# Hybrid encoder block on eight cores: epsilon in the logarithm, Newton last, one fp32 suffix sum

## The chip, the cores and the metric

The kernel runs on the 8 cores of one Trainium2 chip. Each core computes 256 of the 2048 frames and there is no traffic between cores. The metric is the device time in microseconds of the slowest core. A core has TensorE (matmul and the load of its weights), VectorE, ScalarE, GpSimd and SyncE, which issues the DMAs here; each runs its own instructions in order and waits on semaphores.

## What is computed

The block is one layer of a hybrid encoder. After an RMS norm one projection gives two groups of heads: sliding-window attention with sinks, and gated linear attention (GLA). Both are normed, concatenated, projected and added to the stream; a SwiGLU feed-forward layer with its own norm and a last norm follow. The parts that the change touches:

```python
def rms_norm(x, g):
    y = xf * lax.rsqrt(jnp.mean(xf * xf, axis=-1, keepdims=True) + NORM_EPS)
    return (y * g.astype(jnp.float32)).astype(x.dtype)
...
log_a = jax.nn.log_sigmoid((z_g @ w_gla_gate[l]).astype(f32) + b_gla_gate[l].astype(f32)) / GLA_GATE_TAU
...
G = jnp.cumsum(log_a...reshape(B, nc, CHUNK, GLA_HEADS, GLA_DK), axis=2)
G_tot = G[:, :, -1]
k_dec = kc * jnp.exp(G_tot[:, :, None] - G)
dS = jnp.einsum('bnthk,bnthv->nbhkv', k_dec, vc)
```

The state of the linear attention runs through all earlier chunks. exp(G_tot - G) is the exponential of a suffix sum of the log gates; the kernel takes it as a matmul with a triangular matrix.

## The kernel before, in words

Every product that needs accuracy is made of three fp32r matmuls: high times high, low times high and high times low, where the high part is a copy of a tile in the type fp32r and the low part is the rest. ScalarE makes the high part, VectorE the low one (lines L871 and L873 for weights, L898 for feature-major tiles, L912 for token-major tiles).

Stages, by time in the profile: until about 64 us the projections of the core's own two tiles of 128 frames (A1 = k, v and the GLA query; Q; V); until 87 us window attention, between whose steps the projection R is woven; then the prefix loop until 180 us; until 232 us the GLA states, their norm and the output projection; then the feed-forward layer until 424 us, and a tail with the last norm.

The prefix loop has PRE = 15 steps, one for each tile of earlier frames that the core's state needs. Step j has n = j + 2. On TensorE it runs: the K/z projection of tile n (24 matmuls of 272 columns, L1318 to L1320) with the turn of z of tile n - 1 in its middle (L1430), the gate product of tile n - 1 (L1436), the suffix sum of tile n - 2 (L1459, L1460), and from j = 3 on twelve matmuls of 512 columns that add the outer products of tile j - 3 (L1476 to L1478). On ScalarE: the evacuation of K/z (L562) with the row's 1/rms as scale, three functions of the gate (L570 to L574), the exponential of the suffix sum (L581), the squares of a tile that comes later (L534), a high part (L554), the root as exp(-0.5 ln) (L540, L542) and another high part (L525). On VectorE: the parts of z (L921, L924), the log gate (L939), its first row with the carried sum (L950), the log gate's high and low parts (L952, L954), the epsilon (L904), the decayed key and its parts (L965, L970, L972), the Newton step of the root (L884, L886, L888), the copy of the turned z (L931), and two low parts (L898, L912). In steps 8, 10 and 12 ScalarE and VectorE also split one weight unit; in step 7 VectorE multiplies the gate of r.

The order on every engine is written out by hand in scalar(), vector() and tensor(); sync() issues the loads in a fixed order, each behind the semaphore of what frees its buffer. A wait of TensorE on the turned z is a wait for VectorE to come to L931 in its own order.

The norm of the GLA output (gla_norm on ScalarE, gla_root on VectorE), that of h (h_root) and the last one go from ScalarE's squares to VectorE for the mean and epsilon, back to ScalarE for the root, and to VectorE for the Newton step.

## Time and profile before

| | |
|---|---|
| median of 3 runs | 431.93 us (431.08 to 433.65) |
| the profiled execution | 432.59 us |
| its slowest core, first to last instruction | 430.8 us (core 0; the others 424.4 to 430.7) |
| TensorE matmul busy | 403.8 us, 94% |
| VectorE busy | 289.5 us, 67% |
| ScalarE busy | 264.7 us, 61% |
| DMA | 73.04 MB, mean 170 GB/s |

The profile is of one execution on its slowest core. Times are microseconds from the start of the span unless marked ns; PE is TensorE's matmul, PEld its weight load, DVE is VectorE, ACT ScalarE. A line L12 is line 12 of the kernel. Matmuls overlap in the records, so the distance from one start to the next tells what a matmul costs the engine, and the recorded length doesn't. An fp32 matmul that isn't a transpose is recorded as two matmuls.

### The profile page before, as it was taken

To read this page: it belongs to the slowest core of one execution; us is meant where nothing else is said; L and a number is where in the kernel's file an instruction comes from. 1 tells how busy PE (TensorE), PEld (TensorE's weight loads), DVE (VectorE), ACT (ScalarE), POOL (GpSimd) and SP (SyncE) were. 2 spreads that over 40 slices of the span, in tenths; PEclk is the share of its full clock that TensorE was granted. 3 is DMA by queue.
4 is the path that set the end of the run, shared out by engine and by line. 5 is a ranking of instruction groups with operands and counts; after the bars stand their busy time and mean duration, and the time that the engine had idled before them with its cause. 6 is when DMAs were issued, how large, how long until landed. Compare 5 with 4: busy or idle time off the path is not lost.

```text
span 430.8 us, 6101 instructions; the slowest of 8 cores (424.4 to 430.8 us)
## 1 busy us (share of the span) xinstructions
PE 403.8 (94%) x2131; PEld 336.0 (78%) x2131; DVE 289.5 (67%) x622; ACT 264.7 (61%) x524; POOL 0.4 (0%) x5
## 2 busy tenths in 40 slices
PE   3999988997999999999899999999999999999993
PEld 2687776796979888878678888888888899888882
DVE  2667956578999999997658675565655565654324
ACT  4688448887988888665344975647464644633213
POOL 0000000000000000000000000000000000000000
PEclk9999998998999999999979999999999999999997
DMA  7897293057546555116714386636464575585002
GB/s 199 255 306 246 60 306 122 2 197 245 188 122 229 187 172 181 49 35 217 238 50 139 98 281 221 223 124 210 139 214 161 154 285 183 199 253 193 4 0 97
DMA packets 21454, 73.04 MB, mean 170 GB/s; under 512 B 2384, under 2 KB 2864, under 8 KB 21424
## 3 DMA queue, kind: packets, MB, share of 16 engines
q1 hardware_dynamic: 21424, 72.66, 51.3%
q8 instruction: 17, 0.28, 0.3%
q14 instruction: 13, 0.11, 0.1%
HBM read 71.60 MB, written 1.05 MB: 169 GB/s over the span
## 4 chain that ended last, share of the span: by engine, by line
PE 65%; DVE 20%; DMA 6%; ACT 4%; issue 3%; SPq 1%; DVEq 0%; ACTq 0%
PE bank L1685 10%; PE bank L1684 10%; PE bank L1683 10%; DMA raw<-w_in 5%; PE bank L1742 5%; PE bank L1741 5%; PE bank L1740 5%; DVE p_lo L898 3%; DVE wl L873 2%; DVE x_lo L912 2%; PE bank L1347 2%; PE bank L1350 2%; PE bank L1349 2%; PE bank L1580 2%; PE bank L1476 1%
## 5 line engine op out<-in xcount | busy, mean ns | idle before, releaser
L873 DVE SCALAR_TENSOR_TENSOR wl<-raw,gains,wh 128x512 fp32r<-128x512 f32 (+2 forms) x143 | 98.4, 747 | 36.5 <-ACT wh L507 36.4
L507 ACT ACTIVATE wh<-raw,gains 128x512 fp32r<-128x512 f32 (+2 forms) x143 | 91.9, 715 | 19.5 <-DMA raw<-w_in 10.7
L1683 PE MATMUL bank<-wh,ht_hi 128*128 128x512 f32 (+1 forms) x192 | 72.7, 378 | 0.0
L1685 PE MATMUL bank<-wl,ht_hi 128*128 128x512 f32 (+1 forms) x192 | 72.3, 376 | 0.0
L1684 PE MATMUL bank<-wh,ht_lo 128*128 128x512 f32 (+1 forms) x192 | 72.2, 376 | 0.0
L1685 PEld LDWEIGHTS bank<-wl,ht_hi 128*128 128x128 f32 x192 | 36.2, 189 | 7.0
L1683 PEld LDWEIGHTS bank<-wh,ht_hi 128*128 128x128 f32 x192 | 36.2, 189 | 6.9
L1684 PEld LDWEIGHTS bank<-wh,ht_lo 128*128 128x128 f32 x192 | 36.2, 189 | 6.9
L871 DVE TENSOR_TENSOR wl<-raw,wh 128x1024 fp32r<-128x1024 f32 x22 | 26.6, 1223 | 21.7 <-ACT wh L505 21.5
L1347 PE MATMUL bank<-wh,x_hi 128*128 128x512 f32 (+1 forms) x72 | 30.1, 418 | 8.4 <-DVE wl L873 8.2
L1318 PE MATMUL bank<-kz_hi,p_hi 128*128 128x272 f32 x120 | 36.4, 303 | 0.1
L505 ACT ACTIVATE wh<-raw 128x1024 fp32r<-128x1024 f32 x22 | 22.8, 1058 | 21.6 <-PE bank L1742 17.2
L1320 PE MATMUL bank<-kz_hi,p_lo 128*128 128x272 f32 x120 | 35.3, 294 | 0.0
L1319 PE MATMUL bank<-kz_lo,p_hi 128*128 128x272 f32 x120 | 35.1, 293 | 0.0
L1740 PE MATMUL bank<-wh,a_hi 128*128 128x512 f32 x88 | 34.8, 396 | 0.0
L1742 PE MATMUL bank<-wl,a_hi 128*128 128x512 f32 x88 | 34.8, 395 | 0.0
L1741 PE MATMUL bank<-wh,a_lo 128*128 128x512 f32 x88 | 34.8, 395 | 0.0
L1350 PE MATMUL bank<-wl,x_hi 128*128 128x512 f32 (+1 forms) x72 | 28.9, 402 | 0.0
L1349 PE MATMUL bank<-wh,x_lo 128*128 128x512 f32 (+1 forms) x72 | 28.8, 400 | 0.0
L821 ACT ACTIVATE a_hi<-bank 128x512 fp32r<-128x512 f32 (+1 forms) x12 | 6.1, 560 | 32.8 <-PE bank L1696 32.8
L1347 PEld LDWEIGHTS bank<-wh,x_hi 128*128 128x128 f32 x72 | 14.4, 200 | 13.4 <-DVE wl L873 10.8
L1476 PE MATMUL bank<-x_hi,kd_hi 128*128 128x512 f32 (+1 forms) x60 | 23.9, 398 | 0.9 <-DVE stat L1015 0.9
(224 smaller groups left out, 771.7 us busy)
## 6 DMA issues: line engine op xcount, KB each, us to landing
raw<-w_gu SPq DMA_DIRECT2D x44, 512.0 KB, 4.4
raw<-w_down SPq DMA_DIRECT2D x22, 512.0 KB, 4.2
raw<-w_in SPq DMA_DIRECT2D x19, 512.0 KB, 7.6
raw_f<-pre_feat SPq DMA_DIRECT2D x16, 512.0 KB, 3.9
raw_t<-pre_tok SPq DMA_DIRECT2D x16, 512.0 KB, 4.3
raw<-w_out SPq DMA_DIRECT2D x8, 512.0 KB, 5.0
raw<-w_kz SPq DMA_DIRECT2D x4, 272.0 KB, 2.7
raw_f<-own_feat SPq DMA_DIRECT2D x4, 256.0 KB, 6.3
```

The costliest lines, as they stand in the source:

```text
L507: e = act.activation(hi[:, o:o + w], raw[n % RAW_SLOTS][:, o:o + w], ACT.Copy, scale=g)
L873: e = dve.scalar_tensor_tensor(out=lo[:, c], in0=raw[n % RAW_SLOTS][:, c], scalar=g, in1=hi[:, c].bitcast(F32), op0=ALU.mult, op1=ALU.subt ...
L1318: pe.matmul(out, hi, w_hi, start=start, stop=False)
L1347: pe.matmul(bank[:, 0:width], hi, w_hi, start=k == 0, stop=False)
L1349: pe.matmul(bank[:, 0:width], lo, w_hi, start=False, stop=False)
L1350: e = pe.matmul(bank[:, 0:width], hi, w_lo, start=False, stop=k == KT - 1)
L1683: pe.matmul(bank[:, 0:w], hi, w_hi, start=k == 0, stop=False)
L1684: pe.matmul(bank[:, 0:w], lo, w_hi, start=False, stop=False)
L1685: e = pe.matmul(bank[:, 0:w], hi, w_lo, start=False, stop=k == KT - 1)
L1740: pe.matmul(out, hi, w_hi, start=k == 0, stop=False)
L1741: pe.matmul(out, lo, w_hi, start=False, stop=False)
L1742: return pe.matmul(out, hi, w_lo, start=False, stop=k == HT - 1)
```

## The change

Four things are changed. The epsilon of a norm, which VectorE added to the mean square, becomes a bias tile of ScalarE's logarithm; the mean square is kept double so that ScalarE doesn't wait for the Newton step, and the Newton step adds the epsilon itself. In the last norm one half's sum and the epsilon are the bias and the other half's sum is the input. The evacuation of K/z no longer multiplies by 1/rms and no longer waits for it; VectorE multiplies when it takes the parts of z and of the decayed key. The Newton step comes last in VectorE's loop step, and the clamp of r (sigmoid_0) ahead of the loop. The suffix sums take the log gate and the triangular matrix in plain fp32 in one matmul, without high and low parts.

```diff
         def prep_root(pi):
-            act.wait_ge(x_v_ok, pi + 1)
-            if pi:
-                act.wait_ge(x_newton, 3 * pi)
-            act.activation(x_y, x_v, ACT.Ln).then_inc(x_ln, 1)
+            act.wait_ge(x_sq, pi + 1)
+            if pi == 0:
+                act.wait_ge(eps_ok, 1)
+            act.activation(x_y[pi % 2], x_ms[pi % 2], ACT.Ln, bias=eps).then_inc(x_ln, 1)
             act.wait_ge(x_ln, pi + 1)
-            act.activation(x_y, x_y, ACT.Exp, scale=-0.5).then_inc(x_y_ok, 1)
+            act.activation(x_y[pi % 2], x_y[pi % 2], ACT.Exp, scale=-0.5).then_inc(x_y_ok, 1)
...
         def evac_kz(n):
             act.wait_ge(kz_mm, n + 1)
-            act.wait_ge(x_newton, 3 * (n + 1 if n < TILES else n + 2))
             if n >= 3:
                 act.wait_ge(kd_ok, n - 2)
                 act.wait_ge(z_lo_ok, n - 2)
-            act.activation(k_n[n % 3][:, :], kz_bank(n)[:, 0:KZW], ACT.Copy, scale=r_of(n)).then_inc(kz_ev, 1)
+            act.activation(k_n[n % 3][:, :], kz_bank(n)[:, 0:KZW], ACT.Copy).then_inc(kz_ev, 1)
...
             e.then_inc(o_sq, 1)
-            act.wait_ge(g_v_ok, t + 1)
-            act.activation(g_y[t], g_v[t], ACT.Ln).then_inc(g_ln, 1)
+            act.wait_ge(o_sq, t + 1)
+            act.activation(g_y[t], g_ms[t], ACT.Ln, bias=eps).then_inc(g_ln, 1)
...
             i = TILES + t
-            act.wait_ge(h_v_ok, i + 1)
-            act.activation(h_y[i], h_v[i], ACT.Ln).then_inc(h_ln, 1)
+            act.wait_ge(y_sq, 2 * t + 2)
+            act.wait_ge(h_v_ok, t + 1)
+            act.activation(h_y[i], y_ss[t][:, 1:2], ACT.Ln, bias=h_v[i]).then_inc(h_ln, 1)
...
-        def newton(v, y, w, out, done, base):
-
-            dve.tensor_tensor(w, y, y, ALU.mult).then_inc(done, 1)
+        def newton(ms, rest, y, w, out, done, base):
+
+            dve.scalar_tensor_tensor(out=w, in0=y, scalar=-0.5, in1=y, op0=ALU.mult, op1=ALU.mult).then_inc(done, 1)
             dve.wait_ge(done, base + 1)
-            dve.scalar_tensor_tensor(out=w, in0=w, scalar=-0.5, in1=v, op0=ALU.mult, op1=ALU.mult).then_inc(done, 1)
+            dve.scalar_tensor_tensor(out=w, in0=ms, scalar=rest, in1=w, op0=ALU.add, op1=ALU.mult).then_inc(done, 1)
             dve.wait_ge(done, base + 2)
...
-        def prep_mean(pi):
-            dve.wait_ge(x_sq, pi + 1)
+        def prep_newton(pi):
+            dve.wait_ge(x_y_ok, pi + 1)
             if pi:
                 dve.wait_ge(x_newton, 3 * pi)
-            dve.tensor_scalar(x_v, x_ms, EPS, None, ALU.add).then_inc(x_v_ok, 1)
-
-        def prep_newton(pi):
-            dve.wait_ge(x_y_ok, pi + 1)
-            newton(x_v, x_y, x_w, r_x[:, pi:pi + 1], x_newton, 3 * pi)
+            newton(x_ms[pi % 2], EPS, x_y[pi % 2], x_w, r_x[:, pi:pi + 1], x_newton, 3 * pi)
...
         def parts_z(n):
 
             dve.wait_ge(kz_ev, n + 1)
+            dve.wait_ge(x_newton, 3 * (n + 1 if n < TILES else n + 2))
             if n >= 2:
                 dve.wait_ge(zt_mm, n - 1)
             b, z = z_s[n % 2], k_n[n % 3][:, KEYW:KZW]
-            dve.tensor_copy(b[:, :].rearrange("p (a c) -> p a c", a=2)[:, :, 0:RANK].bitcast(F32R),
-                            z.unsqueeze(1).broadcast_to([P, 2, RANK])).then_inc(z_hi_ok, 1)
+            dve.tensor_scalar(b[:, :].rearrange("p (a c) -> p a c", a=2)[:, :, 0:RANK].bitcast(F32R),
+                              z.unsqueeze(1).broadcast_to([P, 2, RANK]), r_of(n), None, ALU.mult).then_inc(z_hi_ok, 1)
             dve.wait_ge(z_hi_ok, n + 1)
-            dve.tensor_tensor(b[:, Z_LO:Z_LO + RANK].bitcast(F32R), z, b[:, Z_HI:Z_HI + RANK],
-                              ALU.subtract).then_inc(z_lo_ok, 1)
+            dve.scalar_tensor_tensor(out=b[:, Z_LO:Z_LO + RANK].bitcast(F32R), in0=z, scalar=r_of(n),
+                                     in1=b[:, Z_HI:Z_HI + RANK], op0=ALU.mult, op1=ALU.subtract).then_inc(z_lo_ok, 1)
...
-                dve.wait_ge(carry_ok, n - TILES + 1)
-            dve.tensor_copy(la_hi[i][:, :], la[i][:, :]).then_inc(la_hi_ok, 1)
-            dve.wait_ge(la_hi_ok, n + 1)
-            dve.tensor_tensor(la_lo[i][:, :], la[i][:, :], la_hi[i][:, :].bitcast(F32), ALU.subtract).then_inc(la_lo_ok, 1)
...
-                dve.tensor_tensor(kdec_own[n][:, :], k, u[n % 2][:, :], ALU.mult).then_inc(kd_ok, 1)
+                dve.scalar_tensor_tensor(out=kdec_own[n][:, :], in0=k, scalar=r_of(n), in1=u[n % 2][:, :], op0=ALU.mult,
+                                         op1=ALU.mult).then_inc(kd_ok, 1)
...
-            dve.tensor_copy(kd_hi[j % 2][:, :], k).then_inc(kd_hi_ok, 1)
+            dve.tensor_scalar(kd_hi[j % 2][:, :], k, r_of(n), None, ALU.mult).then_inc(kd_hi_ok, 1)
             dve.wait_ge(kd_hi_ok, 2 * j + 2)
-            dve.tensor_tensor(kd_lo[j % 2][:, :], k, kd_hi[j % 2][:, :].bitcast(F32),
-                              ALU.subtract).then_inc(kd_ok, 1)
+            dve.scalar_tensor_tensor(out=kd_lo[j % 2][:, :], in0=k, scalar=r_of(n), in1=kd_hi[j % 2][:, :].bitcast(F32),
+                                     op0=ALU.mult, op1=ALU.subtract).then_inc(kd_ok, 1)
...
-        dve.tensor_copy(later_chunk_r, later_chunk)
-        dve.tensor_copy(sums_r[:, P:2 * P], later)
-        dve.tensor_copy(sums_r[:, 2 * P:3 * P], later_old).then_inc(sums_r_ok, 1)
...
-        prep_mean(TILES + 2)
-
-
-        extra = {1: lambda: (sigmoid_0(0), sigmoid_0(1)), 2: att_mean, 4: att_scale, 7: sigmoid_2}
...
-                if j + 1 < PRE:
-                    prep_mean(n + 2)
             if j >= 2:
                 decayed_k(n - 2)
-            if j + 1 < PRE:
-                prep_newton(n + 2)
...
             tok_lo(j)
+            if j + 1 < PRE:
+                prep_newton(n + 2)
...
+                if half:
+                    dve.wait_ge(y_sq, 2 * t + 1)
+                    dve.tensor_scalar(h_v[i], y_ss[t][:, 0:1], EPS, None, ALU.add).then_inc(h_v_ok, 1)
...
-                pe.wait_ge(la_lo_ok, n + 1)
-                pe.matmul(SUF[:, 0:KEYW], later_chunk_r, la_hi[i][:, :], start=True, stop=False)
-                pe.matmul(SUF[:, 0:KEYW], later_chunk_r, la_lo[i][:, :], start=False, stop=True)
+                pe.wait_ge(la_ok, n + 1)
                 pe.wait_ge(cst_in, 16 * CONSTS)
+                pe.matmul(SUF[:, 0:KEYW], later_chunk, la[i][:, :], start=True, stop=True)
...
-            pe.wait_ge(la_lo_ok, n + 1)
-            rows, sums = (OLD, later_old_r) if n == NT - 1 else (slice(0, P), later_r)
-            pe.matmul(SUF[:, 0:KEYW], sums[rows, :], la_hi[i][rows, :], start=True, stop=False)
-            pe.matmul(SUF[:, 0:KEYW], sums[rows, :], la_lo[i][rows, :], start=False, stop=True).then_inc(suf_mm, 1)
+            pe.wait_ge(la_ok, n + 1)
+            pe.wait_ge(carry_ok, n - TILES + 1)
+            rows, sums = (OLD, later_old) if n == NT - 1 else (slice(0, P), later)
+            pe.matmul(SUF[:, 0:KEYW], sums[rows, :], la[i][rows, :], start=True, stop=True).then_inc(suf_mm, 1)
```

## Rows read from the trace of the kernel before

**Rows 1.** By stage: us, busy PE, PEld, DVE, ACT, POOL (xinstructions), PEclk, DMA share, GB/s.

```profile
87.00:106.00 19.00, 15.68 (x109) 14.83 (x108) 15.44 (x44) 15.21 (x34) 0.00 (x0) 0.91 0.66 232
122.10:180.00 57.90, 54.57 (x346) 49.31 (x345) 55.17 (x148) 48.85 (x101) 0.00 (x0) 1.00 0.48 165
180.00:203.00 23.00, 22.98 (x137) 17.97 (x136) 18.89 (x38) 14.64 (x27) 0.00 (x0) 1.00 0.32 112
203.00:232.00 29.00, 26.74 (x161) 21.96 (x160) 18.49 (x42) 14.28 (x36) 0.00 (x0) 0.88 0.38 114
```

**Rows 2.** Waits of TensorE: engine line <- releaser: us in total, times, longest us.

```profile
PE bank L1436 <- DVE z_t L931: 3.3, 5, 0.9
...
PE bank L1430 <- DVE u L939: 2.5, 2, 2.0
```

**Rows 3.** Timeline of TensorE, loop: start us, us, engine line op [idle before].

```profile
106.20 0.47 PE L1476 MATMUL bank<-x_hi,kd_hi 128*128 128x512 f32 x1 [0.86 <-DVE stat L1015]
...
155.91 0.28 PE L1318 MATMUL bank<-kz_hi,p_hi 128*128 128x272 f32 x1
...
159.17 0.28 PE L1459 MATMUL bank<-la_hi,sums_r 128*128 128x256 f32 x1
...
159.41 0.40 PE L1476 MATMUL bank<-x_hi,kd_hi 128*128 128x512 f32 x1
...
162.17 0.28 PE L1318 MATMUL bank<-kz_hi,p_hi 128*128 128x272 f32 x1
...
179.88 0.40 PE L1476 MATMUL bank<-x_hi,kd_hi 128*128 128x512 f32 x1
```

**Rows 4.** Timeline of VectorE, one short loop step.

```profile
149.08 0.42 DVE L939 SCALAR_TENSOR_TENSOR u<-bank,u 128x256 f32<-128x256 f32 x1
...
149.97 0.29 DVE L952 CAST la_hi<-u 128x256 fp32r<-128x256 f32 x1
...
150.71 0.48 DVE L965 SCALAR_TENSOR_TENSOR k_n<-k_n,stat,u 128x256 f32<-128x256 f32 x1
...
155.12 0.42 DVE L939 SCALAR_TENSOR_TENSOR u<-bank,u 128x256 f32<-128x256 f32 x1
```

**Rows 5.** Groups by line, VectorE: xcount | busy us, mean ns | idle before.

```profile
L965 DVE SCALAR_TENSOR_TENSOR k_n<-k_n,stat,u 128x256 f32<-128x256 f32 x15 | 7.2, 477 | 0.0
...
L972 DVE TENSOR_TENSOR kd_lo<-k_n,kd_hi 128x256 fp32r<-128x256 f32 x15 | 6.4, 425 | 0.5
```

**Rows 6.** Timeline of TensorE, end of window attention: fp32 matmuls and their neighbours.

```profile
84.68 0.70 PE L1416 MATMUL bank<-v_m,pt 64*128 64x256 f32 x2
85.31 1.10 PE L1420 MATMUL bank<-kv,pt 128*128 128x64 f32 x8
86.22 0.36 PE L1448 MATMUL bank<-la_hi,sums_r 128*128 128x256 f32 x1
...
86.54 0.50 PE L1452 MATMUL bank<-cst,u 128*128 128x2 f32 x4
86.90 0.37 PE L1318 MATMUL bank<-kz_hi,p_hi 128*128 128x272 f32 x1
87.11 0.29 PE L1319 MATMUL bank<-kz_lo,p_hi 128*128 128x272 f32 x1
```

**Rows 7.** Groups by line, ScalarE.

```profile
L570 ACT ACTIVATE u<-bank 128x256 f32<-128x256 f32 x17 | 6.4, 376 | 1.8 <-PE bank L1436 1.4
...
L590 ACT ACTIVATE s<-bank,stat 128x144 f32<-128x144 f32 x16 | 5.8, 375 | 2.9 <-DVE stat L990 2.9
```

**Rows 8.** Timeline of ScalarE and VectorE, third loop step.

```profile
99.27 0.49 ACT L562 ACTIVATE k_n<-bank,stat 128x272 f32<-128x272 f32 x1 [0.67 <-DVE stat L888]
...
101.22 0.42 DVE L939 SCALAR_TENSOR_TENSOR u<-bank,u 128x256 f32<-128x256 f32 x1
```

**Rows 9.** Timeline of VectorE, start of the loop.

```profile
90.73 0.18 DVE L921 CAST z_s<-k_n 128x32 fp32r<-128x32 f32 x1 [0.96 <-ACT k_n L562]
```

**Rows 10.** Timeline of ScalarE, norm of the GLA output.

```profile
215.21 0.20 ACT L782 ACTIVATE stat<-stat 128x4 f32<-128x4 f32 x1 [0.24 <-DVE stat L1203]
```

More of the change, by code:

```diff
@@ L142, in program @@
     g_in, g_mix, g_ffn = (gains[:, KT * i:KT * i + KT] for i in range(3))
-    sums_r = sbuf("sums_r", [P, 3 * P], F32R)
-    later_chunk_r, later_r, later_old_r = (sums_r[:, i * P:(i + 1) * P] for i in range(3))
     nsnk = sbuf("nsnk", [P, HEADS])
@@ L148, in program @@
     r_x = stat[:, 0:NR]
-    x_ms, x_v, x_y, x_w = (stat[:, 20 + i:21 + i] for i in range(4))
+    x_w, eps = stat[:, NR:NR + 1], stat[:, NR + 1:NR + 2]
+    x_ms, x_y = [stat[:, 20 + i:21 + i] for i in range(2)], [stat[:, 22 + i:23 + i] for i in range(2)]
     neg_m = [stat[:, 24 + 8 * t:32 + 8 * t] for t in range(TILES)]
@@ L156, in program @@
     stat2 = sbuf("stat2", [P, 80])
-    g_ss, g_v, g_y, g_w, g_r = ([stat2[:, 8 * i + 4 * t:8 * i + 4 * t + 4] for t in range(TILES)] for i in range(5))
-    h_ss, h_v, h_y, h_w, h_r = ([stat2[:, 40 + 4 * i + t:41 + 4 * i + t] for t in range(2 * TILES)] for i in range(5))
+    g_ms, g_y, g_w, g_r = ([stat2[:, 8 * i + 4 * t:8 * i + 4 * t + 4] for t in range(TILES)] for i in range(4))
+    h_ms, h_v, h_y, h_w, h_r = ([stat2[:, 40 + 4 * i + t:41 + 4 * i + t] for t in range(2 * TILES)] for i in range(5))
     decay = [stat2[:, 60 + 4 * t:64 + 4 * t] for t in range(TILES)]
@@ L212, in program @@
     gate_raw = u[0][0:Z_STACK, :]
-    la_hi = [sbuf1(f"la_hi{i}", [P, KEYW], F32R) for i in range(2)]
-    la_lo = [sbuf1(f"la_lo{i}", [P, KEYW], F32R) for i in range(2)]
     with ExitStack() as early:
@@ L286, in program @@
     ds_mm, st_ok, o_mm, o_sq = sem("ds_mm"), sem("st_ok"), sem("o_mm"), sem("o_sq")
-    g_v_ok, g_ln, g_y_ok, g_newton, gla_ok = (sem(n) for n in ("g_v_ok", "g_ln", "g_y_ok", "g_newton", "gla_ok"))
+    g_ln, g_y_ok, g_newton, gla_ok = (sem(n) for n in ("g_ln", "g_y_ok", "g_newton", "gla_ok"))
     mt_mm, mt_hi_ok, mt_lo_ok = sem("mt_mm"), sem("mt_hi_ok"), sem("mt_lo_ok")
@@ L608, in att_squares @@
             act.wait_ge(att_ok, t + 1)
[L609 removed]
+            act.wait_ge(x_sq, TILES + 2)
             for c in range(2):
@@ L797, in h_root @@
             if i:
-                act.wait_ge(h_v_ok, i)
+                act.wait_ge(h_sq, i)
             else:
-                act.wait_ge(g_v_ok, TILES)
+                act.wait_ge(o_sq, TILES)
             act.activation(squares2[:, :], h[i][:, :], ACT.Square, scale=D ** -0.5,
-                           accum_out=h_ss[i]).then_inc(h_sq, 1)
-            act.wait_ge(h_v_ok, i + 1)
-            act.activation(h_y[i], h_v[i], ACT.Ln).then_inc(h_ln, 1)
+                           accum_out=h_ms[i]).then_inc(h_sq, 1)
+            act.wait_ge(h_sq, i + 1)
+            act.activation(h_y[i], h_ms[i], ACT.Ln, bias=eps).then_inc(h_ln, 1)
             act.wait_ge(h_ln, i + 1)
@@ L844, in scalar @@
                 act.wait_ge(y_sum, 2 * t + half + 1)
-                act.wait_ge(h_v_ok, TILES + t)
+                if t or half:
+                    act.wait_ge(y_sq, 2 * t + half)
+                else:
+                    act.wait_ge(h_sq, TILES)
                 act.activation(squares2[:, 512 * half:512 * half + 512], h[t][:, 512 * half:512 * half + 512], ACT.Square,
@@ L1044, in vector @@
         e.then_inc(init, 1)
+        dve.memset(eps, EPS).then_inc(eps_ok, 1)
         prep_lo_half(0, 0)
@@ L1132, in vector @@
         prep_lo(TILES + 2)
-        prep_mean(TILES + 2)
-        extra = {1: lambda: (sigmoid_0(0), sigmoid_0(1)), 2: att_mean, 4: att_scale, 7: sigmoid_2}
+        for t in range(TILES):
+            sigmoid_0(t)
+        extra = {2: att_mean, 4: att_scale, 7: sigmoid_2}
         for j in range(PRE):
@@ L1201, in gla_root @@
         def gla_root(t):
-            dve.wait_ge(o_sq, t + 1)
-            dve.tensor_scalar(g_v[t], g_ss[t], 1.0 / DV, EPS, ALU.mult, ALU.add).then_inc(g_v_ok, 1)
             dve.wait_ge(g_y_ok, t + 1)
-            newton(g_v[t], g_y[t], g_w[t], g_r[t], g_newton, 3 * t)
+            newton(g_ms[t], EPS, g_y[t], g_w[t], g_r[t], g_newton, 3 * t)
         def gla_scale(t):
@@ L1233, in h_root @@
         def h_root(i):
-            dve.wait_ge(h_sq, i + 1)
-            dve.tensor_scalar(h_v[i], h_ss[i], EPS, None, ALU.add).then_inc(h_v_ok, 1)
             dve.wait_ge(h_y_ok, i + 1)
-            newton(h_v[i], h_y[i], h_w[i], h_r[i], h_newton, 3 * i)
+            newton(h_ms[i], EPS, h_y[i], h_w[i], h_r[i], h_newton, 3 * i)
         def turn_h(t):
```

32 lines of the change are left out of this document (13 added, 19 removed).

## The prediction, made before the changed kernel was run

> **What bounds the kernel now.** I read the table by stage first, then TensorE's waits, then single steps of the prefix loop on three engines. The stage table [rows 1] shows TensorE busy for 54.57 of 57.90 us in the prefix loop at a granted clock of 1.00, with VectorE at 55.17 and ScalarE at 48.85: two engines near full, one close behind. From 232 us on nothing but TensorE is late, so the edits in those stages (the norm of h) cost and gain nothing. The waits of TensorE [rows 2] name VectorE twice in this kernel's middle: 3.3 us in five pieces for the turned z (L931), and 2.5 us in two pieces for the log gate (L939). These are all that a lighter VectorE can win there, apart from what pieces under the limit of the view add.
>
> TensorE's own length of a step comes from a step in which it never waits: the first matmul of one K/z projection starts at 155.91 and of the next at 162.17 [rows 3], so 6.26 us. From the first outer product (106.20) to that of the last loop step (179.88) [rows 3] it takes 73.68 us for 11 steps, 6.70 each. So 11 x 0.44 = 4.8 us of the loop are not TensorE's own work; they are VectorE's lateness. In a short VectorE step one log gate follows the other after 155.12 - 149.08 = 6.04 us [rows 4]; the steps in which it also splits 1024 columns of weight (SPLIT_STEPS) or multiplies the gate are the long ones, and the mean of both can't be over the 6.70.
>
> **The change, part by part.**
>
> *VectorE in the loop.* Gone are the cast and the subtraction that split the log gate and the epsilon add: from the log gate at 149.08 the decayed key (L965) starts at 150.71 [rows 4]. Without L952, L954 and L904 it can start where the cast of L952 does now, at 149.97 [rows 4], or 0.04 sooner, as it needn't wait for the carry's end; 0.78 us are saved. Added are four pointer scalars per step, two on the decayed key and two on z. L972, a subtraction of 256 columns, takes 425 ns, L965 with a second operation and a pointer scalar 477 [rows 5], so +0.05 each; I take it as fixed and use it for all four, +0.21. Net -0.78 + 0.21 = -0.57 us per step: a short step 5.5 us, the mean at most 6.70 - 0.57 = 6.1. The Newton step moves behind the token subtraction and so the turned z comes earlier still. That is enough to take away the 3.3 us of [rows 2], each piece of which is at most 0.9.
>
> *TensorE in the loop.* It doesn't stay there. Each suffix sum is two fp32r matmuls of 256 columns now, 159.17 to 159.41 [rows 3], 0.24 us for both. It becomes one fp32 matmul. No fp32 matmul of 128 rows and 256 columns is in the trace. The nearest is L1416, fp32, 64 rows by 256 columns, which is recorded as two matmuls and holds the engine from 84.68 to 85.31 [rows 6], 0.63 us. After an fp32 matmul the first fp32r one is long: 86.90 to 87.11 = 0.21 [rows 6] against 0.12, half of the pair's 0.24, so 0.09 more. Going in costs nothing: the pair L1448, L1449 between two fp32 matmuls takes 86.22 to 86.54 = 0.32 [rows 6], which is 0.24 + 0.08. So an upper reading is 0.63 + 0.09 = 0.72 us. L1416 changes the tile height too, which may be in its 0.63; from eight recorded fp32 matmuls of 64 columns in 85.31 to 86.22 (0.11 each [rows 6]) plus 192 columns at half rate (0.16) I get 0.27 per pass, 0.54 for two and 0.63 with the aftermath. I take 0.68. Bounds: 0.24 below (as cheap as the two fp32r) and 1.05 above (the 0.70 us that both records of L1416 last to their end [rows 6], and half as much again for twice the height). So a step of TensorE is 6.26 - 0.24 + 0.68 = 6.70 us, by accident the mean of now. VectorE (6.1) and ScalarE (48.85 of 57.90 us busy [rows 1]) no longer delay it. **Loop: 11 x (6.70 - 6.70) = 0.** The gain on VectorE is paid back on TensorE. The Trainium skill (FP8 and Floating Point Precision, TensorE Precision Notes) says that true fp32 takes four passes through the array. By that rule a suffix is an estimated 256 x 4 / 2.4 GHz = 0.43 us, under my value; this is the cheap rival below.
>
> *ScalarE in the loop.* The evacuation of K/z (L562) loses its pointer scale and its wait for Newton; Ln gains a bias tile. With a bias tile, exp of 144 columns from PSUM takes 375 ns, Abs of 256 without one 376 [rows 7]: 112 columns at 1.2 GHz are an estimated 0.09 us, so a bias tile costs about +0.09, and the lost pointer scale gives about as much back. Nil. The skill (ScalarE: Activation LUTs, What ACT_TABLE_LOAD costs) puts each pointer operand at about 93 ns; the two rows agree, and the sum doesn't change. What matters is the wait: see next.
>
> *The first loop steps.* Here ScalarE and VectorE wait for each other, TensorE for both. ScalarE's evacuation at 99.27 waited 0.67 us for the Newton step; the log gate follows at 101.22 [rows 8] and the turn of z only after that; the first outer product waits until 106.20 behind the chain log gate, high and low part, turned z, prepared tile, decayed key, Newton, fold mean (L1015) [rows 3]. In the new order ScalarE can evacuate right behind its root. It would be 0.8 us earlier, less about 0.55 us by which TensorE now comes later from the two suffix sums in front of the loop (each 0.60 against 86.54 - 86.22 = 0.32 [rows 6], no aftermath as fp32 follows). So evacuation 99.0, and three Scalar operations later, by the distance of [rows 8], the log gate at about 100.7. From there the chain to 106.20 is 4.98 us long now; the split (0.78 with the epsilon add) and the Newton step (three instructions, an estimated 0.5) are gone, two pointer scalars come (0.1): 4.98 - 0.78 - 0.5 + 0.1 = 3.8, and some 0.2 for the turn of z, which VectorE then waits for: about 104.7. **First outer product: 1.5 us earlier**, with the 0.55 us already in. Moving the clamp of r (sigmoid_0, 0.76 us) ahead of the loop costs nothing: VectorE waits 0.96 us for the evacuation at 90.73 [rows 9]. If that cover were gone it would be 0.76 us on the log gate.
>
> *Behind the loop.* Suffix sums of the last two tiles (the last with 32 rows) lie in a stretch where TensorE is busy 22.98 of 23.00 us [rows 1], so 2 x (0.68 - 0.24) = **+0.9 us**. What follows (outer products, the loads behind their semaphore, the states) moves with it.
>
> *GLA norm and tail.* ScalarE's Ln no longer goes over VectorE. In the norm of the first tile the root waits 0.24 us for L1203 [rows 10] and TensorE for the result, so -0.21 + 0.09 (bias tile) = -0.1. The tail has the same hop over VectorE; at the same 0.24 it is -0.24 + 0.09 + 0.05 (pointer scalar in the second Newton instruction) = -0.1. **-0.2 us.** The early stage up to 64 us ends on a load of w_in that is issued behind VectorE's split of the K/z weights, and no edit lies on the way to it: 0. The three casts of the masks and the split of gate 0 stand where VectorE waits for products: 0.
>
> **Sum:** -1.5 + 0 + 0.9 - 0.2 = -0.8 us on a profiled run of 432.59 us (span 430.8). The median of the three runs, 431.93, is 0.7 below it; I put the change on the median: 431.1 us.
>
> **Rivals.**
> *Cheap fp32.* The suffix costs 0.43 us: 256 columns in each of two passes at half of 2.4 GHz, weight loads hidden and no aftermath. Step 6.45; loop 11 x -0.25 = -2.75, behind it +0.4, in front 0.2 instead of 0.55 and so -1.8, and -0.2: -4.4, so 427.6. For it: L1416's 0.63 may carry the change of tile height. Against it: 0.11 us for only 64 columns in fp32. 15%.
> *Dear fp32 (slower).* TensorE becomes the bound and each suffix costs 0.9 to 1.05. It decides from 0.74 us on (15 sums or so, 0.06 over my value, use up the 0.8) and is over 0.5% slower from 0.89. At 1.05: loop 11 x 0.37 = +4.1, behind +1.6, front -0.8, -0.2: +4.7, 436.6; at 0.9, 434.3. For it: no full-height row of this kind, and the record of a pass is long. 18%.
> *The front gains nothing.* ScalarE's in-order queue (token cast, squares, tile cast) is late next, so the first outer product stays at 106.2: 0.7 us over before, 432.6. For it: ScalarE is 15.21 of 19.00 us busy from 87 to 106 [rows 1]. 12%.
> *Clock.* Between 203 and 232 us the granted clock is 0.88 [rows 1]: 29 x 0.12 = 3.5 us of full clock are missing, part of it in waiting. The half clock comes with TensorE's waits for the states and for the GLA norm; if the shorter norm and a loop without waits keep it up, about half of that, 1.7 us, comes on top: 429.4. 10%.
> *Forecast,* fp32 between 0.6 and 0.78: 45%.
>
> **How the numbers follow.** About 0.5% (2.2 us) is what a measurement can tell from no change. Over that faster are the cheap rival and the clock rival: 0.25. Slower: 0.18. Within: 0.57. The suffix cost is used some fifteen times, so +-0.1 us of it are +-1.5 us; with half of each outer rival taken in, the range is 427.8 to 434.2.
>
> **What would show it.** The suffix line of the new kernel: start to next start, one pass and two; right at 0.60 to 0.78. The starts of outer products in the loop, 6.6 to 6.8 us apart and even, with steps of both kinds alike. No wait of TensorE for the turned z. First outer product 1 to 2 us earlier against the first suffix sum. VectorE's busy time lower by 15 steps x 0.57 and what the own tiles had, about 9 us; ScalarE's Ln of the prefix without waits. The forecast is wrong if TensorE still waits for VectorE in the loop (then the step isn't TensorE's), or if the suffix is under 0.5 or over 0.85 us.

## The result, and the profile after

| | before | after |
|---|---|---|
| device time, median | 432.79 us (431.08 to 435.04) | 426.41 us (426.36 to 427.88) |
| profiled execution, slowest core's span | 430.8 us | 424.5 us |
| mean span of the eight cores | 427.4 us | 422.0 us |
| last fp32 matmul of the attention to first outer product | 21.52 | 19.40 |
| 11 loop steps, first outer product to that of the last step | 73.68 on three cores, 75.3 on five | 72.12 on all |
| to the first of the last two tiles' outer products | 13.44 | 13.70 |
| GLA product to the last turned tile before the feed-forward | 9.33 on six cores, 10.90 and 10.20 on two | 9.20 on all |
| that turned tile to TensorE's last matmul | 199.80 | 199.80 (200.25 on one core) |

The ratio is 0.988 (95% interval 0.985 to 0.991): 1.2% faster, where 431.1 us was forecast. In a later comparison the same kernel gave 0.986 (0.983 to 0.988). In some executions, whatever the kernel, some cores run at a lower granted clock (0.81 to 0.95) and take some per cent longer; medians here are of all executions, ratios of the others alone. The rows below the spans are distances between fixed events of TensorE, taken from each core's timeline. They repeat to 0.1 us or better from core to core, while the time in front of them differs by up to 6 us, so they tell more than the times do. The mean core is 5.4 us faster; the slowest gained 6.3, and the two slowest of before (cores 0 and 4) are the two with 10.90 and 10.20 in the table. The four middle rows give -2.12, -2.56 (72.12 against a mean of 74.68), +0.26 and -0.44, so -4.9 of it; the rest lies in stretches that differ from core to core.

The table by stage of the changed kernel, core 2; its rows answer to [rows 1] (us, busy PE, PEld, DVE, ACT, POOL, PEclk, DMA share, GB/s):

```profile
87.00:106.00 19.00, 16.65 (x117) 15.32 (x117) 16.11 (x39) 17.38 (x39) 0.00 (x0) 1.00 0.81 248
122.10:180.00 57.90, 57.78 (x354) 51.94 (x353) 52.51 (x125) 48.47 (x101) 0.00 (x0) 1.00 0.47 158
180.00:203.00 23.00, 23.00 (x148) 18.54 (x147) 18.71 (x28) 14.05 (x24) 0.00 (x0) 1.00 0.45 149
203.00:232.00 29.00, 26.61 (x159) 21.23 (x159) 20.03 (x46) 13.89 (x37) 0.00 (x0) 1.00 0.46 140
```

TensorE is now busy for 57.78 of 57.90 us in the loop; the bound has gone from VectorE to TensorE in most steps, as forecast. The granted clock is 1.00 in all four stages on this core (core 5 has 0.93 from 180 to 203 us), where it was 0.91 in the first and 0.88 in the last on core 0 of before. The gain in the first was not forecast; that in the last was only a rival.

TensorE's waits, against [rows 2]; the waits for the turned z (L1424 is its reader now) are gone from the list, and those for the log gate have halved. Delays too short for the list remain: three steps in the row below take 7.08, 6.77 and 6.63 us.

```profile
PE bank L1418 <- DVE u L939: 1.3, 2, 0.8
...
PE bank L1462 <- DVE stat L1012: 1.0, 1, 1.0
```

TensorE's timeline, against [rows 3]: the first outer product, then two loop steps in a row (L1446 is the suffix sum):

```profile
103.61 0.48 PE L1462 MATMUL bank<-x_hi,kd_hi 128*128 128x512 f32 x1 [1.04 <-DVE stat L1012]
...
109.70 0.60 PE L1446 MATMUL bank<-u,cst 128*128 128x256 f32 x2
109.95 0.58 PE L1462 MATMUL bank<-x_hi,kd_hi 128*128 128x512 f32 x1
110.37 0.39 PE L1463 MATMUL bank<-x_lo,kd_hi 128*128 128x512 f32 x1
...
116.16 0.60 PE L1446 MATMUL bank<-u,cst 128*128 128x256 f32 x2
```

A step without a wait is 116.16 - 109.70 = 6.46 us, not 6.70. From the sum's start at 109.70 the second outer matmul begins 0.67 us later; a usual matmul of 512 columns takes 0.23 of that, so 0.44 is the sum's, in place of the pair's 0.24 [rows 3]. The whole row of steps, from outer product to outer product, is 6.34 6.46 7.08 6.45 6.45 6.77 6.63 6.45 6.46 6.45 6.59.

The same kernel where fp32 matmuls stand next to each other, against [rows 6]:

```profile
84.21 0.70 PE L1404 MATMUL bank<-v_m,pt 64*128 64x256 f32 x2
84.84 1.10 PE L1408 MATMUL bank<-kv,pt 128*128 128x64 f32 x8
85.78 0.65 PE L1436 MATMUL bank<-u,cst 128*128 128x256 f32 x2
86.27 0.50 PE L1438 MATMUL bank<-cst,u 128*128 128x2 f32 x4
```

The full-height sum of the own tile (L1436) holds the engine for 0.49 us, while the matmul of 64 rows, from which I priced it, still takes 0.63. The suffix sum of the last tile has only 32 rows. It stands behind the loop, in before on core 0 (first three lines) as a pair of fp32r matmuls, in the changed kernel on core 2 (last two) as one fp32 matmul:

```profile
189.91 0.38 PE L1459 MATMUL bank<-la_hi,sums_r 32*128 32x256 f32 x1
190.14 0.27 PE L1460 MATMUL bank<-la_lo,sums_r 32*128 32x256 f32 x1
190.34 0.50 PE L1580 MATMUL bank<-wh,mt_hi 128*128 128x512 f32 x1
...
185.84 0.69 PE L1446 MATMUL bank<-u,cst 32*128 32x256 f32 x2
186.47 0.50 PE L1566 MATMUL bank<-wh,mt_hi 128*128 128x512 f32 x1
```

The short pair takes 190.34 - 189.91 = 0.43 us, 0.19 more than a pair of full height; the short fp32 sum takes 186.47 - 185.84 = 0.63, as the one of 64 rows does, and 0.19 to 0.20 more than the sum of full height. The short tile costs the same in both number formats.

One short step of VectorE, against [rows 4]:

```profile
146.90 0.41 DVE L939 SCALAR_TENSOR_TENSOR u<-bank,u 128x256 f32<-128x256 f32 x1
...
147.69 0.47 DVE L962 SCALAR_TENSOR_TENSOR k_n<-k_n,stat,u 128x256 f32<-128x256 f32 x1
...
148.98 0.28 DVE L931 CAST z_t<-bank 96x128 fp32r<-96x128 f32 x1
...
152.51 0.42 DVE L939 SCALAR_TENSOR_TENSOR u<-bank,u 128x256 f32<-128x256 f32 x1
```

Log gate to log gate is 5.61 us (6.04 before; 5.5 forecast), and log gate to decayed key 0.79 (1.63 before). VectorE's busy time on the profiled core fell from 289.5 to 279.7 us (about 9 forecast). The groups by line for VectorE and ScalarE, against [rows 5] and [rows 7]:

```profile
L969 DVE SCALAR_TENSOR_TENSOR kd_lo<-k_n,stat,kd_hi 128x256 fp32r<-128x256 f32 x15 | 7.3, 484 | 0.5
...
L962 DVE SCALAR_TENSOR_TENSOR k_n<-k_n,stat,u 128x256 f32<-128x256 f32 x15 | 7.0, 467 | 0.2 <-ACT u L580 0.2
```

```profile
L561 ACT ACTIVATE k_n<-bank 128x272 f32<-128x272 f32 x17 | 6.5, 388 | 5.3 <-PE bank L1308 5.2
...
L540 ACT ACTIVATE stat<-stat 128x1 f32<-128x1 f32 x18 | 5.1, 284 | 0.2
```

The low part of the decayed key took 425 ns without the pointer scalar and takes 484 with it, +0.06.

### The profile page after: what moved, and what is told of

It is laid out like the page before. It is cut to its first block, busy times and chain, and to the rows that moved or that the text cites. A ratio compares the mean times of both kernels' runs of the same rounds, so it can differ in the third digit from the quotient of the medians.

```text
span 424.5 us, 6015 instructions; the slowest of 8 cores (419.3 to 424.5 us)
## 1 busy us (share of the span) xinstructions
PE 401.3 (95%) x2131; PEld 333.4 (79%) x2131; DVE 279.7 (66%) x564; ACT 264.2 (62%) x524; POOL 0.4 (0%) x5
## 4 chain that ended last, share of the span: by engine, by line
PE 71%; DVE 10%; DMA 9%; ACT 5%; issue 3%; SPq 1%; DVEq 0%; ACTq 0%
PE bank L1671 10%; PE bank L1670 10%; PE bank L1669 10%; DMA raw<-w_in 8%; PE bank L1727 5%; PE bank L1726 5%; PE bank L1728 5%; PE bank L1462 3%; PE bank L1464 3%; PE bank L1463 3%; DVE wl L876 2%; PE bank L1308 2%; PE bank L1306 2%; PE bank L1307 2%; ACT wh L504 2%
## 5 line engine op out<-in xcount | busy, mean ns | idle before, releaser
L1462 PE MATMUL bank<-x_hi,kd_hi 128*128 128x512 f32 (+1 forms) x60 | 26.1, 434 | 1.0 <-DVE stat L1012 1.0
```

## The experiments

Eleven runs, five groups. "Front" is the distance from the last fp32 matmul of the attention to the first outer product, "loop" that of the 11 steps behind it; both are given for every run, as they tell apart what the times alone don't.

**1. Which half brings it: the sums alone, or the norm edits alone**

```diff
 # sums_only: kernel before, with only this (no high and low parts of the log gate)
-pe.matmul(SUF[:, 0:KEYW], sums[rows, :], la_hi[i][rows, :], start=True, stop=False)
-pe.matmul(SUF[:, 0:KEYW], sums[rows, :], la_lo[i][rows, :], start=False, stop=True).then_inc(suf_mm, 1)
+pe.matmul(SUF[:, 0:KEYW], sums[rows, :], la[i][rows, :], start=True, stop=True).then_inc(suf_mm, 1)
```

> The kernel before with the plain fp32 suffix sums alone; norms, evacuation and Newton order stay. Theory (the sums carry the loop): VectorE's step loses 0.78 us and gains nothing, TensorE's step becomes 6.26 - 0.24 + 0.44 = 6.46 us, so first outer product to that of the last loop step takes 72.1 us as in the changed kernel (73.7 before, 75.3 with a half clock in it), no wait for the turned z; from the last attention step to the first outer product about 20.9 us (21.5 before, 19.4 after), since the evacuation still waits for Newton; time 427.5 to 428.5. Rival (the gain comes from taking the epsilon and Newton off ScalarE's way): loop 73 or more and 430.5 or over.

Measured: 428.96 us, ratio 0.995 (0.993 to 0.998); front 21.72, loop 71.04 on four cores and 72.6 on the other four. The sums alone shorten the loop by 2.64 us, 1.1 below what the theory had: all steps but one (6.64) are within 0.01 us of TensorE's own 6.46 or below it. The four cores at 72.6 have a first step of 7.9 (group 4). The front didn't get 0.6 us shorter, as expected; it became 0.2 longer, and 0.17 of that is the one own sum that stands in this segment (0.49 in place of 0.32 [rows 6]). The time is 0.5 us above the expected range.

```diff
 # split_sums: changed kernel with the sums of before. norms_only: the same, and the Newton step ahead of the turned z
+dve.tensor_copy(la_hi[i][:, :], la[i][:, :]).then_inc(la_hi_ok, 1)
+dve.tensor_tensor(la_lo[i][:, :], la[i][:, :], la_hi[i][:, :].bitcast(F32), ALU.subtract).then_inc(la_lo_ok, 1)
...
+pe.matmul(SUF[:, 0:KEYW], sums[rows, :], la_hi[i][rows, :], start=True, stop=False)
+pe.matmul(SUF[:, 0:KEYW], sums[rows, :], la_lo[i][rows, :], start=False, stop=True).then_inc(suf_mm, 1)
```

> The changed kernel with the suffix sums split into fp32r parts again. Theory: TensorE's own step is 6.26 again but VectorE's is 6.04 + 0.21 short and about 7.4 long, so the loop's 11 steps take 73.5 to 75 us with waits for the turned z, the front 20.2 us; 429 to 430.5. Rival (norm edits carry it): 426.4 to 427.3, loop at 72.

> The norm edits alone: epsilon as the logarithm's bias, the root on z and the decayed key by VectorE, the evacuation without a scale; the log gate is split in two and summed twice as before, and the Newton step keeps its old place. If the reading so far holds, the sums bring TensorE's shorter work and the front needs both halves: with the norm edits alone the first outer product comes about 20.5 us after the last fp32 matmul of the attention (21.52 before, 20.33 with the Newton step last), the loop stays at 73 to 75 us on cores without the half clock (VectorE has lost the epsilon add and got four pointer scalars), TensorE goes on waiting for the turned z (L1436) and the half clock in the step behind the first outer product stays on some cores (7.9 us instead of 6.3): some 430 to 431.5 us, no difference from before that can be measured. Rival: the norm edits are what brings the gain and the sums are only a shift of work from VectorE to TensorE; then the loop is even here, without a step of 7.9, the front is at 19.4 to 19.8 and the time at 426.5 to 428.

Measured for split_sums: 431.45 us, ratio 1.001 (0.998 to 1.004); front 20.33, loop 76.06 on three cores and 77.65 on five. For norms_only: 431.4 us, ratio 0.998 (0.996 to 1.000); front 20.76, loop 75.40 on five cores and 77.0 on three. So without the plain sums the change brings nothing that can be measured: what the front gains (1.19 and 0.76 us), the loop loses (2.4 and 1.7). For split_sums the loop came out 1.1 us above its range and the time 1 us; the rival, in which the norm edits carry the gain, fell. TensorE's waits in norms_only show where:

```profile
PE bank L1436 <- DVE z_t L936: 4.9, 5, 1.2
PE bank L1476 <- DVE stat L1021: 2.2, 1, 2.2
PE bank L1430 <- DVE u L944: 1.7, 2, 1.2
```

The wait for the turned z has grown from 3.3 to 4.9 us: the pointer scalars cost VectorE time and the split of the log gate is still there. The norm edits alone came out as expected, but for the loop, which was 0.4 us above its range.

**2. What a plain fp32 sum costs: each done twice**

```diff
+pe.matmul(SUF[:, 0:KEYW], sums[rows, :], la[i][rows, :], start=True, stop=True)
 pe.matmul(SUF[:, 0:KEYW], sums[rows, :], la[i][rows, :], start=True, stop=True).then_inc(suf_mm, 1)
```

> The changed kernel with every suffix sum of the loop computed twice into the same place (the second overwrites). Theory: TensorE is the bound and a plain fp32 sum of 256 columns costs it 0.43 us, so 11 steps take 72.1 + 4.7 = 76.8 us and the time rises by some 5.5 to 6.3 us, to 432.3. Rival (VectorE or ScalarE is still the bound, TensorE has slack): under 2 us more.

Measured: 429.96 us, ratio 0.999 (0.996 to 1.001); front 19.39, loop 75.84. Every step without a wait is 6.89 us instead of 6.46, so one sum costs 0.43. The loop grew by 3.7 us and not by the expected 4.7, and the time stayed below the expected 432.3, because steps that VectorE had delayed took up part of the second sum: the one of 7.08 is still 7.08, those of 6.77 and 6.63 are 6.89 now. TensorE's timeline shows it directly:

```profile
142.19 0.60 PE L1446 MATMUL bank<-u,cst 128*128 128x256 f32 x2
142.63 0.59 PE L1447 MATMUL bank<-u,cst 128*128 128x256 f32 x2
142.87 0.59 PE L1463 MATMUL bank<-x_hi,kd_hi 128*128 128x512 f32 x1
143.29 0.40 PE L1464 MATMUL bank<-x_lo,kd_hi 128*128 128x512 f32 x1
```

The next matmul begins 0.44 us after the first sum. After the second sum the fp32r matmul begins 0.24 us later and the one behind it another 0.42: the sum is recorded as two, its second pass shows only in the next start, and from sum to second outer matmul it is 0.66, as in the changed kernel. The aftermath of 0.09 that I had added is thus no cost of its own.

**3. Where the Newton step stands, and who multiplies**

```diff
 # newton_early: in the changed kernel, the Newton step back ahead of the turned z
+            if j + 1 < PRE:
+                prep_newton(n + 2)
             if j > FILL or j == 0:
                 turned_z(n)
...
             tok_lo(j)
-            if j + 1 < PRE:
-                prep_newton(n + 2)
```

> The changed kernel with the Newton step before the turned z again. Theory (TensorE bounds the loop, VectorE has slack): loop 72.1 to 72.6 us for 11 steps, front up to 0.5 us longer; 426.4 to 427.3. Rival (the move is what takes the wait for the turned z away): that wait returns at 0.3 to 0.5 us in the four long steps, and 428 or over.

Measured: 426.68 us, ratio 0.989 (0.983 to 0.994); front 20.27, loop 71.70. The late place gains 0.88 us in the front (up to 0.5 was expected) and costs 0.43 in the loop, where the theory saw no cost. The rival fell: of the wait for the turned z one piece of 0.2 us is left.

```diff
 # evac_waits: in the changed kernel, ScalarE scales and waits again, the Newton step stays last
+act.wait_ge(x_newton, 3 * (n + 1 if n < TILES else n + 2))
-act.activation(k_n[n % 3][:, :], kz_bank(n)[:, 0:KZW], ACT.Copy).then_inc(kz_ev, 1)
+act.activation(k_n[n % 3][:, :], kz_bank(n)[:, 0:KZW], ACT.Copy, scale=r_of(n)).then_inc(kz_ev, 1)
```

> The changed kernel with the K/z evacuation scaled by ScalarE again and waiting for the Newton step, which stays last in VectorE's step; no pointer scalars on VectorE. Theory (taking Newton out of ScalarE's way gives the front): from the last attention step to the first outer product 21 us or over instead of 19.4, and in the loop ScalarE and VectorE wait in a ring, 72.1 us or more; 428 or over. Rival (the front gain is from the epsilon and the sums): front 19.4 to 20, 426.4 or less, as VectorE is 0.2 us per step lighter.

Measured: 447.86 us, ratio 1.038 (1.034 to 1.042); front 21.87, loop 90.2, 8.2 us a step. Timelines of VectorE and of ScalarE in that kernel:

```profile
145.52 1.22 DVE L902 TENSOR_TENSOR p_lo<-raw_f,p_hi 128x1024 fp32r<-128x1024 f32 x1 [1.37 <-ACT p_hi L522]
...
149.39 0.16 DVE L892 SCALAR_TENSOR_TENSOR stat<-stat 128x1 f32<-128x1 f32 x1
```

```profile
149.63 0.49 ACT L562 ACTIVATE k_n<-bank,stat 128x272 f32<-128x272 f32 x1 [4.14 <-DVE stat L892]
```

It is a ring: VectorE waits 1.37 us for a high part that ScalarE makes behind its evacuation, the Newton step stands at the end of VectorE's step, and ScalarE waits 4.14 us for it. The two edits belong together: a late Newton step is only affordable because ScalarE no longer needs it. In the third loop step of before this wait is only 0.67 us [rows 8].

```diff
 # front_only: late Newton step up to the third loop step, early from then on; the evacuation scaled by ScalarE again once it is early
+NEWTON_EARLY = 3
...
+            if NEWTON_EARLY <= j < PRE - 1:
+                prep_newton(n + 2)
             if j > FILL or j == 0:
                 turned_z(n)
...
-            if j + 1 < PRE:
+            if j < NEWTON_EARLY:
                 prep_newton(n + 2)
```

> The changed kernel, but from the fourth loop step on the Newton step is early and from the fifth on the evacuation is scaled by ScalarE. Theory (the late Newton step and the pointer scalars help only in the first three steps, and cost the loop 1.1 us of waits): front 19.4 us, loop 71.1 us, 1.0 us faster than the changed kernel: 425.4. Rival (the waits come from the order at the seventh step alone): loop 72.

Measured: 425.1 us, ratio 0.986 (0.982 to 0.990); front 19.39, loop 71.21, with steps of 6.44 to 6.46 behind the third. Against newton_early the loop is 0.5 us shorter (71.70 - 71.21); the edit takes away the pointer scalars and gives ScalarE the scale back, and which of the two does it isn't separated. Both costs to the loop can be had back while the front is kept.

```diff
 # mixed_sums: front_only, with the split sums of before for six tiles
+SPLIT_SUMS = (6, 7, 10, 12, 14, 15)
```

> As front_only, with the suffix sums of six tiles (those whose split falls into a short VectorE step) in fp32r high and low parts and the others plain. Theory (a fp32r pair is 0.2 us shorter on TensorE, and VectorE has 1.2 us to spare in a short step of 6.46): loop 71.1 - 6 x 0.2 = 69.9 us, 424.2. Rival (VectorE has no such slack, as its short step becomes 6.1 and the next is long): waits for the turned z return and the loop is 71 or more.

Measured: 426.82 us, ratio 0.988 (0.985 to 0.992); front 19.50, loop 73.03. The rival was right. Steps that begin behind a split sum are shorter (6.24 to 6.28), but four of the steps in which VectorE splits the log gate grew, to 7.58, 7.02, 7.02 and 7.15, and TensorE waits for the turned z again:

```profile
PE bank L1461 <- DVE z_t L953: 1.9, 4, 0.9
```

Short TensorE steps are worth nothing while VectorE can't follow.

**4. The half clock**

The five cores of before with a loop of 75.3 us have one step of 7.9 to 8.0 where the three others have 6.33: the first behind the first outer product. On core 1 of before the table by stage (same columns as above) gives, for the stretch around it and for the loop behind it:

```profile
97.80:104.30 6.50, 4.88 (x15) 3.84 (x15) 5.96 (x18) 4.39 (x13) 0.00 (x0) 0.50 0.73 256
104.60:160.00 55.40, 53.19 (x338) 48.30 (x337) 50.89 (x137) 47.66 (x97) 0.00 (x0) 1.00 0.55 181
```

and TensorE's timeline there:

```profile
96.26 0.29 PE L1430 MATMUL bank<-cst,z_s 128*96 128x128 f32 x1 [2.00 <-DVE u L939]
...
97.15 0.29 PE L1318 MATMUL bank<-kz_hi,p_hi 128*128 128x272 f32 x1
97.27 0.29 PE L1319 MATMUL bank<-kz_lo,p_hi 128*128 128x272 f32 x1
...
97.53 0.43 PE L1318 MATMUL bank<-kz_hi,p_hi 128*128 128x272 f32 x1
97.76 0.43 PE L1319 MATMUL bank<-kz_lo,p_hi 128*128 128x272 f32 x1
...
100.68 0.77 PE L1476 MATMUL bank<-x_hi,kd_hi 128*128 128x512 f32 x1 [1.62 <-DVE stat L1015]
101.24 0.63 PE L1477 MATMUL bank<-x_lo,kd_hi 128*128 128x512 f32 x1
101.67 0.63 PE L1478 MATMUL bank<-x_hi,kd_lo 128*128 128x512 f32 x1
```

After a wait of 2.00 us and 1.2 us of work the matmuls of 272 columns go from 0.12 to 0.23 us apart, the lower of the two levels (1.2 instead of 2.4 GHz), and the first eight outer matmuls are 0.43 apart instead of 0.23: 8 x 0.2 = 1.6 us. On the four other cores with the long step the half clock begins only behind the first outer product, after a second wait of 2.26 us; core 4 of before, same columns:

```profile
105.60:108.90 3.30, 3.30 (x9) 2.59 (x8) 2.82 (x11) 2.76 (x8) 0.00 (x0) 0.50 0.47 176
```

Core 6 has the same two waits, 1.99 and 2.25 us, and stays at 1.00 from 85 to 110 us, so such a wait isn't enough by itself. On core 0, the slowest and the one that I had read, the same dip lies a little earlier against the work. The table by stage for core 0 of before, ahead of the first outer product (106.20 [rows 3]) and behind it:

```profile
101.90:105.00 3.10, 3.10 (x16) 3.10 (x15) 3.00 (x8) 2.63 (x6) 0.00 (x0) 0.53 0.93 312
106.20:112.00 5.80, 5.80 (x36) 5.29 (x37) 5.25 (x16) 5.19 (x13) 0.00 (x0) 1.00 0.38 143
```

There it falls on a stretch that VectorE's chain sets, and costs nothing. To see whether the waits cause it, the kernel before got matmuls without use in TensorE's two waits:

```diff
+        def filler(count):
+            for _ in range(count):
+                pe.matmul(B[4][:, 0:KZW], kz_hi[:, 0, 0:P], kz_hi[:, 1, :], start=True, stop=True)
...
+                    if n == TILES + 3:
+                        filler(16)
...
+            if j == 3:
+                filler(12)
```

> The kernel before with 28 idle matmuls of 272 columns in TensorE's two waits of the fourth loop step (16 before the turn of z, 12 before the first outer product), whose results are overwritten. Theory (the 1.6 us that five of eight cores lose in the step after the first outer product is a half clock that follows these waits): that step takes 6.3 us on all eight cores, the loop 73.7 on all, the front 21.5 or up to 0.5 more; the time 0.3 to 1 us under before. Rival (the half clock has another cause, power or the other cores): several cores still show 7.9 us in that step.

Measured: 430.08 us in the profiled execution (431.45 is the median of before on that chip), with too few executions for an interval, so a gain in time isn't shown; front 21.53, loop 73.68 on all eight cores, with 6.31 to 6.36 us for the step behind the first outer product everywhere. The front is unchanged, so the filler removed the dip and nothing else. This is one execution on eight cores, of which seven had a dip near that place in before. In the changed kernel the waits at that place are 0.85, 0.47 and 1.04 us, and no core has the step; newton_early, whose longest are 1.4, has none either. In sums_only, split_sums and norms_only, with a longest wait there of 2.1, 1.8 and 2.2 us, it came on four, five and three cores. In evac_waits the wait is 2.1 us too, but lies earlier: four cores had a dip, all of it over before the first outer product, and the step behind it is 6.34 to 6.37 us on all eight.

**5. A version that goes further**

```diff
 # key_first: front_only, and in the third loop step the prepared tile's low part last
                 if j <= FILL:
                     turned_z(n)
-                    prep_lo(n + 3)
+                    if j < FILL:
+                        prep_lo(n + 3)
...
             if j >= 2:
                 decayed_k(n - 2)
+            if j == FILL:
+                att_mean()
+                prep_lo(n + 3)
```

> As front_only, and in the third loop step VectorE does the decayed key and the mean of the fold ahead of the low part of the prepared tile, which now stands between the turned z and the decayed key. Theory: the first outer product waits for the fold's mean at the end of VectorE's queue and for nothing else, so it comes 0.8 to 1.0 us earlier: front 18.4 to 18.6 instead of 19.39, the loop unchanged at 71.2, 424.1 us. Rival: TensorE's projection waits for the prepared tile instead, and what the first outer product gains the loop gives back (a first step of 7.0 to 7.3 us instead of 6.34): 425.1 us, as front_only.

Measured: 424.75 us, ratio 0.981 (0.978 to 0.984), where 424.1 was expected; front 18.13, loop 71.32, first step 6.45. The first outer product came 1.26 us earlier than in front_only, more than expected, and the loop gave back only 0.1:

```profile
100.53 0.60 PE L1476 MATMUL bank<-u,cst 128*128 128x256 f32 x2
100.91 0.47 PE L1492 MATMUL bank<-x_hi,kd_hi 128*128 128x512 f32 x1
```

The first outer product now stands 0.38 us behind its suffix sum, with no wait left. The rival fell: the projection isn't late for the prepared tile.

> The changed kernel itself, beside the two others on the same chip. Every theory expects the ratio that was measured, 0.988 within 0.003, the first outer product 19.4 us after the last fp32 matmul of the attention, the loop at 72.1 us on all cores, and no step at half clock. If the gain came from the state of one chip, the ratio is nearer to 1 and a step of 7.9 us comes back on some cores.

Measured: 425.57 us, ratio 0.986 (0.983 to 0.988); front 19.4 (19.54 on one core), loop 72.11 to 72.17 on all eight cores, no step of 7.9. The gain repeats. Against key_first in the same comparison the medians are 0.8 us apart, the segments 1.27 + 0.82 = 2.1; the span of the mean core, over the executions that the ratios use, is 421.51 against 419.41 us, 2.1 apart as well. The time is that of the slowest core, and moves with the loads ahead of the segments too.

## Why the prediction was wrong

**The step that failed** is "I take 0.68" for the plain fp32 suffix sum. It costs 0.43 us (experiment 2), so a step of TensorE is 6.46 us and not 6.70. I took the price from a neighbour with 64 rows [rows 6], and added an aftermath of 0.09 that sum_twice doesn't show. The neighbour's excess comes of its short tile. The trace of before had the row that tells it: the pair of 32 rows takes 0.43 us, 0.19 more than a pair of full height, and 0.63 - 0.19 = 0.44. My own sign of being wrong, a suffix under 0.5 us, came true. The cheap rival had the price, 0.43, and I gave it 15%. The Trainium skill's rule (FP8 and Floating Point Precision, TensorE Precision Notes), four passes for true fp32, makes an estimated 0.43 us for 256 columns at 2.4 GHz. The price in sum_twice, 0.43, agrees.

That rival's total, -4.4 us, is near the measured gain partly by luck: its loop of -2.75 takes VectorE to be never late, where -1.56 was measured, and the 1.3 us of the clock, below, aren't in it.

**Loop.** Forecast 0, measured -1.56 on a core without the half clock. The sums alone give -2.64 (sums_only), near the -2.75 of the cheap rival. The norm edits with the Newton step early give back 0.66 (newton_early, 71.70 against 71.04), about 0.5 of it the pointer scalars and the unscaled evacuation together (front_only), and the late Newton step another 0.43. My VectorE step of 5.5 us was near (5.61 measured), yet "no longer delay it" held only for the short steps: the long ones, in which VectorE also scales the attention output (att_scale, 1.14 us at L1021 alone) or splits weights, come ahead of steps of 7.08 and 6.77 us. This is a second step of the prediction that failed, and the cheap sum brought it out: in sum_twice, with 6.89 us a step, only the 7.08 is left of it. Pointer scalars cost 0.06 rather than 0.05 each, and bias tile and lost scale on ScalarE cancelled as said: 284 ns instead of 0.20 us for the logarithm, 388 ns instead of 0.49 us [rows 8] for the evacuation. The Trainium skill (ScalarE: Activation LUTs, What ACT_TABLE_LOAD costs) has about 93 ns for a pointer operand; the two differences here, +0.08 and -0.10 us, agree.

**Front.** Forecast -1.5 from the start of the span, with two dearer own sums in it. The segment holds only the second of them (the first starts at 73.77 us), so by the same sum it is -1.5 - 0.28 = -1.8; measured -2.12. The timelines of ScalarE and VectorE in the third loop step, against [rows 8]:

```profile
98.06 0.38 ACT L561 ACTIVATE k_n<-bank 128x272 f32<-128x272 f32 x1
```

```profile
99.66 0.42 DVE L939 SCALAR_TENSOR_TENSOR u<-bank,u 128x256 f32<-128x256 f32 x1
```

Measured from the last fp32 matmuls of the attention (84.68 before [rows 6], 84.21 after) the evacuation is 14.59 - 13.85 = 0.74 us earlier and the log gate 16.54 - 15.45 = 1.09; I had 0.3 and 0.5, with one dearer sum instead of two 0.5 and 0.8. The chain from log gate to first outer product is 103.61 - 99.66 = 3.95 us; I had 4.0. So the chain behind the log gate was right, and the 0.3 us were missing ahead of it. There I had charged 0.28 for the sum, and 0.49 against 0.32 makes 0.17. What makes up the other 0.2 isn't settled: the parts don't add up in the front. The sums alone give +0.2, the norm edits alone -0.76, both together -1.25; the late Newton step gives -0.43 with the split sums and -0.88 with the plain ones. Each shortens one side of the chain between ScalarE and VectorE, and the other side hides part of it. The rival in which the front gains nothing fell, though its reason was partly true: the evacuation now follows ScalarE's root without any idle time, so ScalarE's queue is indeed next.

**Behind the loop.** Forecast +0.9, measured +0.26: two sums dearer by 0.19 and 0.20 would be +0.39. It is the same error of price; the last 0.1 isn't explained.

**GLA norm and tail.** Forecast -0.2, measured -0.13 and -0.1. In the tail, from ScalarE's last read of the accumulator to its last scaling it is 420.67 - 419.25 = 1.42 us after, and was 427.01 - 425.49 = 1.52. The timeline of ScalarE at the first tile's norm shows the logarithm without the 0.24 us of [rows 10] and longer by its bias tile:

```profile
212.41 0.22 ACT L777 ACTIVATION_READ_ACCUMULATOR squares<-bank 128x1 f32 x1
212.66 0.30 ACT L781 ACTIVATE stat<-stat 128x4 f32<-128x4 f32 x1
212.99 0.20 ACT L783 ACTIVATE stat<-stat 128x4 f32<-128x4 f32 x1
```

From the read of the accumulator to the exponential it is 0.58 us, 0.69 before.

**The clock.** This term was missing where it mattered. I saw 0.88 between 203 and 232 us and made it a rival of 1.7 us; it was that kind of thing, on two cores of eight (10.90 and 10.20 instead of 9.33), and it went. The 0.91 between 87 and 106 [rows 1] I passed over: on the core I read it costs nothing, but on five others it cost 1.6 us. Together that is 5/8 x 1.6 + (1.57 + 0.87)/8 = 1.3 us for the mean core. The filler shows that TensorE's standing idle in those waits is behind the first of these, though it doesn't follow every such wait (core 6); that a wait causes the second, in the GLA norm, was not tried. Nor is it shown that the change ended the second: in clock_filler and sums_only, which keep the GLA norm of before, the distance is 9.3 us on all eight cores. Of the 1.3 us, 0.3 may thus be chance.

**The sum.** Between the events of the table the forecast for the mean core was -1.8 + 0 + 0.9 - 0.1 = -1.0. The loop missed by -1.56, the part behind it by -0.64, the front by -0.3 and the clock by -1.3: -4.8, and the segments have -4.9. Of the 3.8 us missed, 2.2 are in the main the price of one sum, mis-sized by 0.25 us and used in every step, less what VectorE's lateness took back; 1.3 are the clock.

## What to carry to other kernels

When an edit puts an operation into every step of a loop whose engine is the bound, its price decides; if the nearest row differs in shape (here the tile height), look for a second pair of rows that shows what the shape alone costs, and until then keep the whole span between the prices open instead of taking a middle. Waits of TensorE can cost more than their own length: read the granted clock of every core, not of the slowest alone, wherever TensorE waits for about 2 us ahead of a dense stretch. Where two edits lie on one ring (who multiplies by 1/rms, when it is computed), try each without the other: the late Newton step without the other made this kernel 3.8% slower than before.
